# Seven rounds of four strips in two ring halves, and up to two light experts beside a heavy one

## The chip, the core and the metric

The kernel runs on one core of one Trainium2 chip. The metric is the device time of one execution in microseconds (us): the median of several runs. The profile is one execution recorded by the hardware profiler; all times below come from it or from the timed runs.

## What is computed

A two-layer decoder step over 256 prompt rows and 32 sample rows (288 tokens, model width 1024, float32). Layer 0 has attention, a recurrent mixer and a dense feed-forward block; layer 1 has a pooling mixer and a mixture of experts (MoE). The change touches the MoE alone:

```python
def swiglu(h, wg, wu, wd):
    return jnp.einsum('btf,fd->btd', jax.nn.silu(h @ wg) * (h @ wu), wd)

def moe_ffn(h, router_w, router_b, wg, wu, wd):
    logits = jnp.einsum('btd,de->bte', h, router_w).astype(f32) + router_b
    top_v, top_i = lax.top_k(logits, TOP_K)                      # TOP_K = 2
    gates = jax.nn.softmax(top_v, axis=-1)
    combine = jnp.einsum('btk,btke->bte', gates, jax.nn.one_hot(top_i, N_EXPERTS, dtype=f32))
    y = jnp.zeros(h.shape, f32)
    for e in range(N_EXPERTS):                                   # 8 experts
        y = y + combine[..., e:e + 1] * swiglu(h, wg[e], wu[e], wd[e]).astype(f32)
    return y.astype(h.dtype)
```

Each expert has gate and up weights of 1024 x 3584 and down weights of 3584 x 1024, 44 MB in all, so that 352 MB of weights come from memory for the 8 experts. The kernel does not compute every token with every expert: it sorts the 2 x 288 (token, expert) pairs by expert, and an expert sees only its own tokens.

## The kernel before, in words

**Strips and rounds.** The hidden width of an expert, 3584, is cut into 28 strips of 128. A round takes 7 strips (`ROUNDS, SUBS = 4, 7`), in two parts of 4 and 3 (`PARTS`), so an expert takes 4 rounds. The weights of a round lie in a ring of six places of 2 MB in SBUF: gate, up and down of the first part in three of them (2 MB each), of the second part in the other three (1.5 MB each). One round fills the whole ring. What the second part's three places leave over holds `xe_few` (the columns of the light expert's tokens), `sum_few` (its running sums) and the `plan`.

**Light and heavy.** An expert of at most 64 tokens (`HALF`) is light: `light_round` (L630) keeps 64 tokens stationary and streams the weights, 512 columns a matmul for four strips and 384 for three; gate and up results land in two halves of one bank, ACT applies silu, DVE multiplies, PE turns the product (`turn`), ACT copies it back, PE multiplies with down (`down`), and DVE adds the round's result to `sum_few`. A heavier expert is taken by `heavy_round` (L679): the weights are stationary and the tokens stream, 144 (`MID`) or 192 (`CAP`) columns a matmul, and the down results accumulate in four banks over all its rounds. At an expert's end the light sums are stored to `expert_rows` by ACT; heavy sums are turned (`heavy_rows`, L728) and stored after that.

**Order.** DVE makes the plan on the chip (`moe_plan`, L993): expert 0 comes first and alone, since its loads start before the plan is known; then each heavy expert is paired with a light one; what is left over comes alone at the end. A word per slot says what it holds (`slot_of_plan`, L732). Every engine has its own loop over the slots and over the 4 rounds of a slot; in a pair, a round of the heavy expert alternates with one of the light expert. With this input there are five light and three heavy experts, and the slots are: expert 0 (light) alone; a heavy one of CAP columns with a light one; a heavy one of MID columns with a light one, twice; a light one alone.

**Who waits for what.** SP issues the loads in `moe_round` (L897), six a round; each waits until PE has used up what lay in its place, as told by semaphores that PE raises (`moe_gate`, `moe_up`, `moe_down`). PE's program is `moe_tensor` (L924); the matmuls of light and heavy rounds are all issued by the helper `mm`, L1122. Between rounds PE's sequencer computes the round's number and the semaphore values that belong to it (L935 to L940), and branches over `held` (there is a heavy expert), `many` (it has CAP columns; `by_kind`, L917) and `light`. ACT's and DVE's loops are `scalar_items` (L773) and `vector_items` (L856). POOL waits for the last store and then gathers each token's two rows.

Of the kernel before, what the change touches and what calls it, by code (L numbers as in the profile page):

```python
# [267 lines left out]
ROUNDS, SUBS = 4, 7  # L268
PARTS = ((0, 4), (4, 3))
# [9 lines left out]
def build_program(nc, a, y_p, y_s, k_p, k_s, v_p, v_s, lf_p, lf_s, st_p, st_s, sh_p, sh_s, pool_p, pool_s):  # L279

    ctx = ExitStack()
    with ctx:
# [176 lines left out]
        NPLAN = ITEMS + 1  # L459
        plan = ring[0:1, 4 * SLOT + 3 * DC * P:4 * SLOT + 3 * DC * P + 4 * NPLAN + 8].bitcast(I32)  # L460
# [19 lines left out]
        yrow = Region(other).cut(2, D)  # L480
        xback = R.cut(3, D)
        sg = R.cut(2, 512)
        few = Region(other, R.at)
        eaT_few = few.cut(SUBS, HALF)
        ea = few.cut(2, 512)
        eaT = R.cut(8, CAP)
        assert few.at <= R.at
        assert R.at >= FF_END
# [41 lines left out]
        pairs = R.cut(1)  # L530
# [39 lines left out]
        def tile_source(g):  # L570
# [14 lines left out]
            if kind == "down":  # L585
# [5 lines left out]
        PLACES = {("gate", 0): 0, ("up", 0): SLOT, ("down", 0): 2 * SLOT,  # L591
                  ("gate", 1): 3 * SLOT, ("up", 1): 4 * SLOT, ("down", 1): 5 * SLOT}

        def moe_tile(kind, part):

            n = PARTS[part][1]
            v = ring[:, PLACES[kind, part]:PLACES[kind, part] + DC * P * n]
            return v.rearrange("p (c f) -> p c f", c=n if kind == "down" else DC)

        xe_few = ring[:, 3 * SLOT + DC * P * 3:3 * SLOT + DC * P * 3 + DC * HALF].rearrange("p (c t) -> p c t", c=DC)  # L600
        sum_few = ring[:, 3 * SLOT + DC * P * 3 + DC * HALF:4 * SLOT]

        def loaded(kind, part):

            return s(f"w_{kind}{part}")
# [24 lines left out]
        def light_round(pe, mm, R):  # L630

            B = banks.tiles

            def hidden(part, c0, c1):
                gate, up = moe_tile("gate", part), moe_tile("up", part)
                w = P * PARTS[part][1]
                b = B[part]
                for c in range(c0, c1):
                    m = mm(b[0:HALF, 0:w], xe_few[:, c, :], up[:, c, :], c == 0, c == DC - 1)
                    if c == DC - 1:  # L640
                        m.then_inc(s("moe_up"), 2)
                    m = mm(b[HALF:P, 0:w], xe_few[:, c, :], gate[:, c, :], c == 0, c == DC - 1)
                if c1 == DC:
                    m.then_inc(s("moe_gate"), 2)

            def turn(part):
                pe.wait_ge(*after("moe_act", 5 * R + 2 * part + 2))
                for j in range(PARTS[part][1]):
                    m = mm(B[TURN + part][:, HALF * j:HALF * (j + 1)], ea[0:HALF, part, P * j:P * (j + 1)],
                           ident[0:HALF, 0:HALF], True, True)  # L650
                m.then_inc(s("moe_turn"), 1)

            def down(part):
                pe.wait_ge(*after("moe_silu", 6 * R + 3 * part + 3))
                pe.wait_ge(loaded("down", part), 16 * R + 16)
                j0, n = PARTS[part]
                w = moe_tile("down", part)
                for j in range(n):
                    for p in range(2):
                        m = mm(B[TURN][HALF * p:HALF * (p + 1), :], eaT_few[:, j0 + j, :], w[:, j, 512 * p:512 * (p + 1)],  # L660
                               j0 + j == 0, j0 + j == SUBS - 1)
                        if part and j == n - 1 and p == 0:
                            m.then_inc(s("moe_acc"), 3)
# [3 lines left out]
            pe.wait_ge(loaded("gate", 0), 16 * R + 16)  # L667
            pe.wait_ge(loaded("up", 0), 16 * R + 16)
            hidden(0, 0, DC)
            pe.wait_ge(loaded("gate", 1), 16 * R + 16)  # L670
            pe.wait_ge(loaded("up", 1), 16 * R + 16)
# [7 lines left out]
        def heavy_round(pe, mm, R, k, heavy):  # L679

            B = banks.tiles

            def hidden(part):

                j0, n = PARTS[part]
                for p in range(2):
                    pe.wait_ge(*after("moe_act", 5 * R + (-2, 0, 1, 2)[2 * part + p]))
                    for half, kind in enumerate(("gate", "up")):
                        if p == 0:
                            pe.wait_ge(loaded(kind, part), 16 * R + 16)  # L690
                        w = moe_tile(kind, part)
                        for q in range(min(2, n - 2 * p)):
                            at = P * (2 * p + q)
                            for c in range(DC):
                                m = mm(B[2 * p + half][:, k * q:k * (q + 1)], w[:, c, at:at + P], xe[:, c, 0:k], c == 0, c == DC - 1)
                            if part + p + half + q == 0:
                                m.then_inc(s("moe_turn"), 2)
                        m.then_inc(s(f"moe_{kind}"), 1)

            def down(part):  # L700
                pe.wait_ge(*after("moe_act", 5 * R + 2 * part + 2))
                pe.wait_ge(loaded("down", part), 16 * R + 16)
                j0, n = PARTS[part]
                w = moe_tile("down", part)
                for c in range(DC):
                    for j in range(n):
                        m = mm(B[ACC + c // 2][:, k * (c % 2):k * (c % 2 + 1)], w[:, j, P * c:P * (c + 1)], eaT[:, j0 + j, 0:k],
                               False, j == n - 1)
                    if part and c % 2 and c < DC - 1:
                        m.then_inc(s("moe_acc"), 1)  # L710
                m.then_inc(s("moe_down"), 1)

            hidden(0)
            hidden(1)
            pe.wait_ge(s("acc_zero"), heavy + 1)
            down(0)
            down(1)

# [13 lines left out]
        def slot_of_plan(engine, i):  # L732
# [3 lines left out]
            for at, top in ((0, 1), (1, 1), (2, 1), (3, 1), (4, 15), (8, 15)):  # L736
# [3 lines left out]
        def take_tokens(act, i):  # L740

            held, _, _, both, x, _ = slot_of_plan(act, i)
            at = act.value_load(plan[0:1, bass.ds(x + COL * NPLAN, 1)], min_val=0, max_val=2 * N)
            act.activation(xe_few, xall[:, :, bass.ds(at, HALF)], ACT.Copy).then_inc(s("xe_ready"), 1)
            with act.If(held > 0):
                at = act.value_load(plan[0:1, bass.ds(x + both + COL * NPLAN, 1)], min_val=0, max_val=2 * N)
# [4 lines left out]
        def scalar_light(act, R):  # L751

            B = banks.tiles
            for part, (j0, n) in enumerate(PARTS):
                act.wait_ge(*after("moe_gate", 4 * R + 2 * part + 2))
                if part == 0:
                    act.wait_ge(*after("moe_act", 5 * R - 1))
                act.activation(sg[0:HALF, part, 0:P * n], B[part][HALF:P, 0:P * n], ACT.Silu).then_inc(s("moe_silu"), 2)  # L758
                act.wait_ge(*after("moe_turn", 2 * R + part + 1))
                act.wait_ge(*after("moe_down", 2 * R))  # L760
                act.activation(eaT_few[:, j0:j0 + n, :], B[TURN + part][:, 0:n * HALF].rearrange("p (j q) -> p j q", j=n),  # L761
                               ACT.Copy).then_inc(s("moe_silu"), 1)

        def scalar_heavy(act, R, k):

            B = banks.tiles
            for p in range(4):
                w = k * min(2, SUBS - 2 * p)
                act.wait_ge(*after("moe_gate", 4 * R + p + 1))
                act.wait_ge(*after("moe_act", 5 * R + (-2, 0, 1, 2)[p]))  # L770
                act.activation(sg[:, p % 2, 0:w], B[2 * (p % 2)][:, 0:w], ACT.Silu).then_inc(s("moe_silu"), 3 if p == 3 else 1)  # L771
# [2091 lines left out]
```

## Time and profile before

| | us |
|---|---|
| median of 3 runs | 1843.08 (1842.88 to 1846.43) |
| profiled execution, its own time | 1848.15 |
| span of the profiled execution | 1846.3 |
| PE busy | 1691.4 (92%) |
| MoE, from the first matmul of expert 0 to the last of the lone light expert | 791 to 1820 |
| DMA over the span | 260 GB/s mean |

PE is TensorE's matmul, PEld its weight load, DVE, ACT, POOL and SP the other engines; a name with q (PEldq, ACTq) is the sequencer of that engine. A share of busy time is a mean over stages with different limits, so the table by stage in the rows below says more than the share of the span.

### The profile page before, as it was taken

Reading aid. Unit: us, or ns where it says so; the run is one execution under the profiler, and the core shown is the slowest. Engines: PE = TensorE matmul, PEld = TensorE weight load, DVE = VectorE, ACT = ScalarE, POOL = GpSimd, SP = SyncE. Lnnn points to the kernel's source line nnn. Section 1 sums busy time; section 2 is a strip of 40 time slices with the busy share of each in tenths; the row PEclk is TensorE's granted clock in tenths of the full one; section 3 lists DMA queues with packets and bytes.
Section 4 is the critical chain, followed back from the end, with each engine's and each line's share of the span. In section 5 each row is a group of like instructions: output and inputs, shape, how many; then the busy total and the mean of one; then the engine's idle time right before and its main releaser. Section 6 shows DMA issues by size and latency. Waiting matters only on the chain.

```text
span 1846.3 us, 28143 instructions
## 1 busy us (share of the span) xinstructions
PE 1691.4 (92%) x11184; PEld 1249.5 (68%) x11185; DVE 363.8 (20%) x778; ACT 231.3 (13%) x458; POOL 91.0 (5%) x142
## 2 busy tenths in 40 slices
PE   5999799889999995987999999999999999999874
PEld 3677677667777774732779797797788679777321
DVE  2226754420111147500000000100000100001102
ACT  2113333210000013200100000000000100000001
POOL 4000510100000004000000000000000000000001
PEclk8999898899999997788999999999999999999987
DMA  9762333733565553069968879699999989999995
GB/s 340 264 219 91 97 100 77 270 120 106 214 228 205 205 206 114 1 249 386 394 235 313 304 255 351 242 352 359 339 345 371 342 320 368 358 348 342 391 389 196
DMA packets 234979, 480.25 MB, mean 260 GB/s; under 512 B 16320, under 2 KB 90436, under 8 KB 234772
## 3 DMA queue, kind: packets, MB, share of 16 engines
q1 hardware_dynamic: 229259, 470.46, 70.9%
q0 software_dynamic: 4080, 5.44, 1.0%
q10 hardware_dynamic: 1568, 3.34, 0.5%
q8 instruction: 52, 0.85, 0.2%
q14 instruction: 20, 0.16, 0.0%
HBM read 472.13 MB, written 7.44 MB: 260 GB/s over the span
## 4 chain that ended last, share of the span: by engine, by line
PE 81%; DMA 7%; DVE 5%; SPq 3%; issue 2%; ACT 1%; ACTq 0%; DVEq 0%
PE bank L1122 80%; DMA ring<-in_moe_w_up 5%; DMA ring<-in_ada_w 1%; SPq L2772 1%; SPq L2779 1%; SPq L2754 0%; DVE wide L2175 0%; DVE wide L2596 0%; DMA ring<-in_state_rwkv 0%; PE bank L728 0%; DVE ring L2458 0%; PE bank L1308 0%; ACT other L761 0%; PE bank L1781 0%; SPq L2803 0%
## 5 line engine op out<-in xcount | busy, mean ns | idle before, releaser
L1122 PE MATMUL bank<-wide,ring 128*128 128x144 f32 (+4 forms) x4560 | 699.5, 320 | 16.6 <-DVE wide L2187 9.3
L1122 PEld LDWEIGHTS bank<-wide,ring 128*128 128x128 f32 (+2 forms) x4560 | 620.9, 184 | 100.1 <-issue 31.9
L1122 PE MATMUL bank<-ring 128*64 128x512 f32 (+4 forms) x1824 | 292.7, 475 | 38.9 <-DMA ring<-in_moe_w_up 26.0
L1122 PE MATMUL bank<-other,ring 128*128 128x144 f32 (+3 forms) x1760 | 275.4, 324 | 0.0
L1122 PEld LDWEIGHTS bank<-other,ring 128*128 128x128 f32 (+1 forms) x1760 | 251.5, 187 | 24.1 <-issue 5.0
L1122 PEld LDWEIGHTS bank<-ring 128*64 128x64 f32 (+2 forms) x1824 | 118.9, 147 | 193.6 <-issue 187.5
L1122 PE MATMUL bank<-ring,other 128*64 128x512 f32 x560 | 128.0, 596 | 8.4 <-ACT other L761 8.4
L834 DVE TENSOR_TENSOR other<-other,bank 64x512 f32<-64x512 f32 (+1 forms) x40 | 24.5, 613 | 442.1 <-ACT other L758 442.1
L852 DVE TENSOR_TENSOR other<-other,bank 128x288 f32<-128x288 f32 (+3 forms) x48 | 21.4, 446 | 350.9 <-PE bank L1122 324.7
L1122 PEld LDWEIGHTS bank<-ring,other 128*64 128x64 f32 x560 | 38.4, 137 | 75.5 <-issue 64.3
L1122 PEld LDWEIGHTS bank<-const,other 64*128 64x128 f32 (+3 forms) x624 | 55.0, 166 | 33.6 <-issue 28.4
L758 ACT ACTIVATE other<-bank 64x512 f32<-64x512 f32 (+1 forms) x40 | 21.6, 541 | 393.7 <-PE bank L1122 381.7
L771 ACT ACTIVATE other<-bank 128x288 f32<-128x288 f32 (+3 forms) x48 | 19.3, 404 | 360.8 <-PE bank L1122 349.0
L1122 PE MATMUL bank<-const,other 64*128 64x64 f32 (+4 forms) x624 | 62.3, 264 | 0.3
L1810 ACT ACTIVATE other<-bank 128x512 f32<-128x512 f32 (+6 forms) x71 | 35.8, 528 | 178.8 <-PE bank L1122 146.1
L1122 PE MATMUL bank<-ring,silucT 128*32 128x512 f32 x384 | 48.3, 635 | 5.6 <-DMA ring<-in_ada_w 5.6
L2733 POOL TENSOR_TENSOR small<-const 128x1 f32<-128x1 f32 x1 | 0.2, 193 | 1075.7 <-DMA expert_rows<-ring 1075.7
L2553 DVE TENSOR_TENSOR other<-other,bank 128x288 f32<-128x288 f32 x22 | 10.0, 454 | 163.6 <-PE bank L1122 163.6
L2091 ACT ACTIVATE other<-bank 128x288 f32<-128x288 f32 x22 | 9.0, 411 | 217.3 <-PE bank L1122 217.3
L1122 PE MATMUL bank<-other 128*128 128x288 f32 (+3 forms) x128 | 33.4, 438 | 2.5 <-DVE other L977 1.5
L761 ACT ACTIVATE other<-bank 128x256 f32<-128x256 f32 (+1 forms) x40 | 14.3, 358 | 159.4 <-PE bank L1122 159.4
L1122 PE MATMUL bank<-wide,const 128*128 128x288 f32 (+1 forms) x82 | 27.6, 479 | 4.0 <-ACT wide L1827 2.2
(361 smaller groups left out, 861.9 us busy)
## 6 DMA issues: line engine op xcount, KB each, us to landing
ring<-in_moe_w_gate SPq DMA_DIRECT2D x32, 2048.0 KB, 8.1
ring<-in_moe_w_up SPq DMA_DIRECT2D x32, 2048.0 KB, 12.7
ring<-in_moe_w_down SPq DMA_DIRECT2D x32, 2048.0 KB, 16.7
ring<-in_ada_w SPq DMA_DIRECT2D x24, 2048.0 KB, 11.3
ring<-in_moe_w_gate SPq DMA_DIRECT2D x32, 1536.0 KB, 11.1
ring<-in_moe_w_up SPq DMA_DIRECT2D x32, 1536.0 KB, 14.8
ring<-in_moe_w_down SPq DMA_DIRECT2D x32, 1536.0 KB, 16.5
ring<-in_w_in SPq DMA_DIRECT2D x5, 2048.0 KB, 9.2
```

What stands on the lines that cost most here:

```text
L758: act.activation(sg[0:HALF, part, 0:P * n], B[part][HALF:P, 0:P * n], ACT.Silu).then_inc(s("moe_silu"), 2)
L761: act.activation(eaT_few[:, j0:j0 + n, :], B[TURN + part][:, 0:n * HALF].rearrange("p (j q) -> p j q", j=n), ACT.Copy).then_inc(s("moe_sil ...
L771: act.activation(sg[:, p % 2, 0:w], B[2 * (p % 2)][:, 0:w], ACT.Silu).then_inc(s("moe_silu"), 3 if p == 3 else 1)
L834: dve.tensor_tensor(ea[0:HALF, part, 0:P * n], sg[0:HALF, part, 0:P * n], B[part][0:HALF, 0:P * n], ALU.mult)\
L852: dve.tensor_tensor(eaT[:, 2 * p:2 * p + n, 0:k], sg[:, p % 2, 0:n * k].rearrange("p (c q) -> p c q", c=n), B[2 * (p % 2) + 1][:, 0:n * k] ...
L1122: return pe.matmul(out, lhsT, rhs, start=start, stop=stop, skip_group_check=True)
L1810: me.give(act.activation(out, in_, ACT.Copy), sem)
L2091: me.give(act.activation(ffsilu[:, n % 2, :], banks[f"gate{n}"][:, 0:N], ACT.Silu), s("silu_ready"))
L2553: do(TT(ffact[:, i % 2, n % 4, :], ffsilu[:, n % 2, :], banks[f"up{n}"][:, 0:N], ALU.mult), s("act_ready"))
L2733: me.step(pool.tensor_tensor(small[:, 50:51], ident[:, 0:1], ident[:, 0:1], ALU.add), s("pool_chain"))
L2772: return sp.value_load(pages[0:1, NPG * q + j:NPG * q + j + 1], min_val=0, max_val=a["cache_fox_k"].shape[1] - 1)
L2779: sp.dma_start(dst, src).then_inc(s(sem), 16)
```

## The change

- `ROUNDS, SUBS = 7, 4`: a round is 4 strips, with 2 MB each of gate, up and down. It takes three places of the ring, one half; the next round takes the other half. An expert takes 7 rounds.
- `LIGHTS = 2`: up to two light experts share a slot with a heavy one. A slot's rounds go heavy, light, light, heavy, and so on. The planner's pairing becomes one that gives each heavy expert a light one, and then a second one as far as there are any: with this input the slots are expert 0 alone, CAP heavy with two lights, MID heavy with one, MID heavy with one.
- Half and semaphore value of a round depend on its number `R`, known only on the chip: `by_place` on PE and SP branches on `R & 1` to one of two copies of the round's code.
- A load of round `R` waits for the end of the same kind in round `R - 2`.
- A light round's hidden product is two matmul groups of 256 columns instead of 512 and 384.
- `xe_few`, `sum_few` and `plan` move out of the ring, and there are two of the first two. ACT copies two lights' columns at each slot. A heavy expert's rows wait for the stores of up to two lights.

The core of the diff:

```diff
-ROUNDS, SUBS = 4, 7
-PARTS = ((0, 4), (4, 3))
+ROUNDS, SUBS = 7, 4
+LIGHTS = 2
...
+        def moe_tile(kind, odd):
+            at = SLOT * (3 * odd + KINDS.index(kind))
+            return ring[:, at:at + SLOT].rearrange("p (c f) -> p c f", c=SUBS if kind == "down" else DC)
...
         def take_tokens(act, i):
-            act.activation(xe_few, xall[:, :, bass.ds(at, HALF)], ACT.Copy).then_inc(s("xe_ready"), 1)
+            for l in range(LIGHTS):
+                at = act.value_load(plan[0:1, bass.ds(x + (l + COL * NPLAN), 1)], min_val=0, max_val=2 * N)
+                act.activation(xe_few[:, l], xall[:, :, bass.ds(at, HALF)], ACT.Copy).then_inc(s("xe_ready"), 1)
...
         def scalar_items(act):
-                        act.wait_ge(*after("rows_out", 32 * x + 32 * both))
+                        act.wait_ge(*after("rows_out", 32 * x + 32 * lights))
...
         def moe_round(...):
-                elif kind == "down":
-                    sp.wait_ge(*after("moe_down", 2 * R - 1 + part))
-                else:
-                    sp.wait_ge(*after(f"moe_{kind}", 4 * R - 2 + 2 * part))
+                else:
+                    sp.wait_ge(*after(f"moe_{kind}", 2 * R - 2))
...
         def moe_tensor(pe, mm):
+                def by_place(R, body):
+                    odd = pe.snap(R & 1, min_val=0, max_val=1)
+                    turn_ = pe.snap(16 * (R >> 1) + 16, min_val=16, max_val=8 * ROUNDS * ITEMS + 16)
+                    with pe.If(odd > 0):
+                        body(turn_, 1)
+                    with pe.Else():
+                        body(turn_, 0)
...
-                        turn = pe.snap(first + r * both, min_val=0, max_val=ROUNDS * ITEMS)
+                        first = pe.snap(ROUNDS * x + r * items, min_val=0, max_val=ROUNDS * ITEMS)
                         with pe.If(held > 0):
-                            by_kind(pe, many, lambda k: heavy_round(pe, mm, turn, k, heavy))
-                        with pe.If(light > 0):
-                            light_round(pe, mm, turn + both)
+                            by_place(first, lambda turn_, odd: by_kind(
+                                pe, many, lambda k: heavy_round(pe, mm, first, turn_, odd, k, heavy)))
+                        for l in range(LIGHTS):
+                            with pe.If(lights > l):
+                                R = pe.snap(first + held + l, min_val=0, max_val=ROUNDS * ITEMS)
+                                by_place(R, lambda turn_, odd: light_round(pe, mm, R, turn_, odd, l))
...
         def moe_plan(dve, do):
-            do(TT(pairs, pairs, upper[:, 0:1], ALU.min))
-            do(STT(seat, rank, pairs, rank, ALU.min, ALU.add))
...
+            do(TT(one, wide_, both, ALU.min))
+            do(TT(two, both, one, ALU.subtract))
+            do(TT(two, two, wide_, ALU.min))
+            do(TT(both, one, two, ALU.add))
+            do(STT(seat, rank, one, rank, ALU.min, ALU.add))
+            do(STT(seat, rank, two, seat, ALU.min, ALU.add))
...
```

**On PE, from the end of a light round back to the next heavy round.** The names: `bank` is PSUM, `ring` the weights, `other` and `wide` the tokens' side; an ISA or REGISTER_ALU row is work of the sequencer alone, `x5` counts matmuls. Before, the last down group and the way back:

```order
L1122 MATMUL bank<-ring,other 64x512 [waits w_down1,moe_silu]
L1122 MATMUL bank<-ring,other 64x512 x5
L943 UNCONDITIONAL_BRANCH
L935 REGISTER_ALU
L935 COMPARE_AND_BRANCH
```

Before, on PE at the loop's top, up to the first matmul of a heavy round (CAP columns):

```order
L938 REGISTER_ALU
L938 ISA
L941 COMPARE_AND_BRANCH [waits out_dve,out_act]
L919 REGISTER_ALU x2
L919 COMPARE_AND_BRANCH
L687 REGISTER_ALU x2
L687 ISA
L687 REGISTER_ALU
L687 ISA
L690 ISA [waits moe_act]
L1122 MATMUL bank<-wide,ring 128x192 [waits w_gate0]
```

After, the last down group and the way back:

```order
L1138 MATMUL bank<-ring,other 64x512 [waits moe_silu]
L1138 MATMUL bank<-ring,other 64x512 x3
L919 UNCONDITIONAL_BRANCH
L924 REGISTER_ALU
L924 COMPARE_AND_BRANCH
```

After, the top up to the first matmul of a heavy round (CAP columns, odd half):

```order
L929 COMPARE_AND_BRANCH [waits out_dve,out_act]
L917 REGISTER_ALU x2
L917 ISA
L917 REGISTER_ALU
L917 COMPARE_AND_BRANCH
L898 REGISTER_ALU x2
L898 COMPARE_AND_BRANCH
L677 ISA
L680 ISA [waits moe_act]
L1138 MATMUL bank<-wide,ring 128x192 [waits w_gate1]
```

The last down group has four matmuls instead of six, the branch on the half (L917) stands ahead of the one on the width (L898), and some of the register work of the round itself is gone.

**On SP, the loads of one round.** Before, the first loads of a round of a lone expert (behind the pairs' code):

```order
L909 ISA
L915 ISA [waits moe_gate]
L915 DMA ring<-in_moe_w_gate 128x8x512
L915 DMA ring<-in_moe_w_up 128x8x512 [waits moe_up]
L909 REGISTER_ALU
L915 ISA [waits moe_gate]
L915 DMA ring<-in_moe_w_gate 128x8x384
L915 DMA ring<-in_moe_w_up 128x8x384 [waits moe_up]
L907 ISA
L915 DMA ring<-in_moe_w_down 128x4x1024 [waits moe_down]
```

After, one round, in the copy for one half of the ring:

```order
L1115 COMPARE_AND_BRANCH
L888 REGISTER_ALU
L894 ISA [waits moe_gate]
L894 DMA ring<-in_moe_w_gate 128x8x512
L894 DMA ring<-in_moe_w_up 128x8x512 [waits moe_up]
L894 ISA [waits moe_down]
L894 DMA ring<-in_moe_w_down 128x4x1024
L1115 UNCONDITIONAL_BRANCH
```

Three loads of 2 MB a round stand where six of 2 and 1.5 MB stood, behind a branch on the half.

## Rows read from the trace of the kernel before

**Rows 1.** Busy time by stage: start:end, us, busy, PE clock, DMA share, GB/s

```profile
core 0: us, PE busy (x) PEld busy (x) DVE busy (x) ACT busy (x) POOL busy (x), PEclk, DMA share, GB/s
791.00:895.20 104.20, 87.47 (x424) 35.30 (x424) 7.66 (x12) 9.31 (x18) 0.00 (x0) 0.93 0.94 350
895.20:1205.90 310.70, 302.88 (x1784) 252.92 (x1784) 19.73 (x36) 18.70 (x38) 0.00 (x0) 1.00 0.81 295
1205.90:1459.90 254.00, 249.05 (x1784) 198.55 (x1784) 18.12 (x36) 17.32 (x38) 0.00 (x0) 1.00 0.97 351
1715.50:1820.10 104.60, 88.89 (x424) 36.09 (x424) 6.97 (x11) 7.91 (x18) 0.00 (x0) 0.92 0.98 367
```

**Rows 2.** Timeline of PE: start, us, form, count, [idle before <-what ended it]

```profile
841.47 13.11 PE L1122 MATMUL bank<-ring 128*64 128x512 f32 x56 [5.77 <-DMA ring<-in_moe_w_up]
895.24 36.66 PE L1122 MATMUL bank<-wide,ring 128*128 128x192 f32 x224 [2.96 <-issue]
953.00 10.96 PE L1122 MATMUL bank<-ring 128*64 128x512 f32 x56 [2.90 <-issue]
...
1768.61 13.74 PE L1122 MATMUL bank<-ring 128*64 128x512 f32 x56 [5.80 <-DMA ring<-in_moe_w_up]
```

**Rows 3.** Timeline of PE: one heavy and one light round of the CAP pair

```profile
973.82 36.67 PE L1122 MATMUL bank<-wide,ring 128*128 128x192 f32 x224
1010.32 18.36 PE L1122 MATMUL bank<-other,ring 128*128 128x192 f32 x112
1028.62 10.96 PE L1122 MATMUL bank<-ring 128*64 128x512 f32 x56
1039.50 1.10 PE L1122 MATMUL bank<-const,other 64*128 64x64 f32 x8
1040.54 1.51 PE L1122 MATMUL bank<-ring 128*64 128x384 f32 x8
1041.88 3.60 PE L1122 MATMUL bank<-ring,other 128*64 128x512 f32 x16
1045.41 0.88 PE L1122 MATMUL bank<-const,other 64*128 64x64 f32 x6
1046.71 2.80 PE L1122 MATMUL bank<-ring,other 128*64 128x512 f32 x12 [0.42 <-ACT other L761]
1049.43 36.67 PE L1122 MATMUL bank<-wide,ring 128*128 128x192 f32 x224
```

**Rows 4.** Timeline of PE: a MID pair's light end, and its next heavy round

```profile
1265.39 2.79 PE L1122 MATMUL bank<-ring,other 128*64 128x512 f32 x12 [0.42 <-ACT other L761]
1268.12 27.71 PE L1122 MATMUL bank<-wide,ring 128*128 128x144 f32 x224
1295.66 13.88 PE L1122 MATMUL bank<-other,ring 128*128 128x144 f32 x112
1309.48 2.79 PE L1122 MATMUL bank<-ring 128*64 128x512 f32 x12
```

**Rows 5.** Timeline of PE: from the CAP pair to the next pair

```profile
1201.82 1.96 PE L728 MATMUL bank<-const,wide 128*128 128x128 f32 x16 [1.09 <-DVE ring L842]
1205.95 6.27 PE L1122 MATMUL bank<-wide,ring 128*128 128x144 f32 x49 [2.17 <-issue]
```

**Rows 6.** Sequencer rows by line, light-to-heavy boundary, then all branches: ns min/median/max

```profile
L935 PEldq COMPARE_BRANCH  x1: 214/214/214, 971.2 to 971.2; - x1
L690 PEldq FUSED_REGOPS  x1: 37/37/37, 973.1 to 973.1; - x1
L919 PEldq COMPARE_BRANCH  x20: 67/210/4827, 894.4 to 1708.2; - x20
L941 PEldq COMPARE_BRANCH  x20: 67/72/3828, 786.1 to 1790.4; - x20
```

**Rows 7.** Timeline, all engines: row stores after the last MID pair, and at the end

```profile
1709.78 0.60 PE L1122 MATMUL bank<-ring,other 128*64 128x512 f32 x2
1714.09 1.17 ACTq L817 DMA_DIRECT2D expert_rows<-ring  x2
1722.19 0.39 ACTq L793 DMA_DIRECT2D expert_rows<-other  x1
...
1817.26 2.79 PE L1122 MATMUL bank<-ring,other 128*64 128x512 f32 x12 [0.42 <-ACT other L761]
1821.68 1.16 ACTq L817 DMA_DIRECT2D expert_rows<-ring  x2
1824.69 0.19 POOL L2733 TENSOR_TENSOR small<-const 128x1 f32<-128x1 f32 x1 [1075.67 <-DMA expert_rows<-ring]
```

**Rows 8.** DMA issues of 1708 to 1730 us: KB each, us to landing

```profile
expert_rows<-other ACTq DMA_DIRECT2D x1, 512.0 KB, 6.8
```

**Rows 9.** Timeline: an operation of DVE's plan, and PE behind the plan

```profile
756.44 0.17 DVE L1011 TENSOR_SCALAR low<-low 128x8 f32<-128x8 f32 x1
766.71 1.33 PE L1122 MATMUL bank<-other 128*128 128x288 f32 x2 [0.47 <-DVE other L977]
```

**Rows 10.** The page's GB/s in 40 slices of 46.2 us

```profile
GB/s 340 264 219 91 97 100 77 270 120 106 214 228 205 205 206 114 1 249 386 394 235 313 304 255 351 242 352 359 339 345 371 342 320 368 358 348 342 391 389 196
```

More of the change, by code:

```diff
@@ L677, in light_round, with heavy_round @@
             down(1)
-        def heavy_round(pe, mm, R, k, heavy):
+        def heavy_round(pe, mm, R, turn_, odd, k, heavy):
             B = banks.tiles
[L683 to L704, printed above, removed]
@@ L705, in down @@
+            pe.wait_ge(s("acc_zero"), heavy + 1)
+            pe.wait_ge(loaded("down", odd), turn_)
+            w = moe_tile("down", odd)
+            for p in range(2):
+                pe.wait_ge(*after("moe_act", 5 * R + 2 * p + 2))
                 for c in range(DC):
[L706 to L709, printed above, removed]
+                    for j in range(2 * p, 2 * p + 2):
+                        m = mm(B[ACC + c // 2][:, k * (c % 2):k * (c % 2 + 1)], w[:, j, P * c:P * (c + 1)], eaT[:, j, 0:k],
+                               False, j == SUBS - 1)
+                    if p and c % 2 and c < DC - 1:
@@ L766, in scalar_heavy @@
             B = banks.tiles
[L767 to L771, printed above, removed]
+            for p in range(2):
+                act.wait_ge(*after("moe_gate", 2 * R + p + 1))
+                act.wait_ge(*after("moe_act", 5 * R))
+                act.activation(sg[:, p, 0:2 * k], B[2 * p][:, 0:2 * k], ACT.Silu).then_inc(s("moe_silu"), 3)
         def scalar_items(act):
@@ L776, in scalar_items, with sums_out @@
             with act.Fori(0, ITEMS) as i:
-                held, many, light, both, x, heavy = slot_of_plan(act, i)
-                def sums_out(k):
+                held, many, lights, x, heavy = slot_of_plan(act, i)
+                def sums_out(k, R):
                     for j in range(2):
@@ L859, in vector_items, with sums_out @@
             with dve.Fori(0, ITEMS) as i:
-                held, many, light, both, x, heavy = slot_of_plan(dve, i)
-                def sums_out(k):
+                held, many, lights, x, heavy = slot_of_plan(dve, i)
+                def sums_out(k, R):
                     for j in range(2):
@@ L931, in moe_tensor @@
             with pe.Fori(0, ITEMS) as i:
-                held, many, light, both, x, heavy = slot_of_plan(pe, i)
-                with pe.If(held + light > 0):
+                held, many, lights, x, heavy = slot_of_plan(pe, i)
+                def by_place(R, body):
[5 more added lines that the diff above has]
+                        body(turn_, 0)
```

261 lines of the change are left out of this document (139 added, 122 removed).

## The prediction

> **What bounds the kernel now.** I read the table by stage first [rows 1]. It shows two kinds of stage. In the pairs PE is busy for 302.9 of 310.7 us and for 249.1 of 254.0 us at full clock: TensorE sets their time. Expert 0 and the lone light expert at the end have PE busy for 87 and 89 of 104 us, the DMA share is 0.94 and 0.98, and both take 104 us although their matmuls are those of any light expert. The timeline of PE says why: at the head of their rounds it waits 5.8 us for a load of up weights [rows 2]; such waits stand at 841 and 1769 us and again one round later. These two stages are bound by the weights' stream. Then I read one heavy and one light round in a pair [rows 3, 4]: every group begins when the one before ends, but for 0.42 us at the second copy of the light round, so a pair is a sum of PE's groups. A light round takes 1049.43 - 1028.62 = 20.81 us, a CAP heavy round 1028.62 - 973.82 = 54.80 us, a MID heavy round 1309.48 - 1268.12 = 41.36 us.
>
> **The change, part by part.** The sum is made against the profiled execution's own time, 1848.15 us; the median of the runs is 5.07 us lower, and the same sum is taken from it.
>
> *The lone light expert goes into the CAP group.* Its stage of 104.6 us goes, and the step into it, which cost about as much as the one from the first pair to the second: from the end of the first pair's last matmul at about 1200.7 us to 1205.95 us, 5.3 us [rows 5]. What stays is its PE time. A new light round, from starts in [rows 3]: 56 records of 256 columns instead of 32 of 512 and 24 of 384 (14,336 for 25,600 columns: 10.88 x 0.56 = 6.1 us), half of the first turn 0.5, the last eight hidden records 0.9, down 3.53 / 2 = 1.8, second turn and its copy 0.9, second down 2.72 x 8/12 = 1.8: 12.0 us, and I take 12.2, since less work stands between a turn and the copy it waits for. Seven rounds are 85.4 us. 85.4 - 104.6 - 5.3 = **-24.5 us**. The loads allow it: a CAP turn of heavy, light, light (31.4 + 12.2 + 12.2 us and its boundaries) needs 18.9 MB in some 58 us, 325 GB/s, and a MID turn 12.6 MB in 38 us, 330 GB/s; the page's slices of the stages that load without a pause are 389 and 391 GB/s [rows 10].
>
> *The other three lights in groups.* 85.4 instead of 4 x 20.81 = 83.2 us each: **+6.3 us** (the copy is waited for 7 times, not 4). *The heavies*: 7 x 31.3 us for 4 x 54.80 and 7 x 23.6 for 4 x 41.36 is the same work; +0.5 each for more turns of the loop, **+1.5**.
>
> *Expert 0.* It stays bound by the stream, which now cannot start its third round before the first has left a half. I give **+2.3 us**, bounds 0 and +8. The plan's part of it can be counted: 11 more operations of DVE in one chain, each 0.17 us [rows 9] and about 0.2 from start to start. PE's first gather of tokens stands behind the plan on DVE, and ACT's copy of the tokens behind that. That is 2.2 us, wholly on PE's path and partly hidden by the stream.
>
> *The boundary from a light round to a heavy one.* This is the step that decides the sign. PE's sequencer issues the last down group, and while that runs it goes back to the loop's top, computes the round's number and takes its branches. Before, it reaches L935 at 971.2 and the last register operation ahead of the matmul, L690, at 973.1 us [rows 6], with its taken branches at 0.21 us and others at 0.07: 2.0 us, and some 0.3 for the branch that leaves the light round. The last down group has 12 records, 2.7 us [rows 3, 4], so PE sees none of it: the heavy round at 973.82 and the one at 1268.12 start with no idle time. After, that group has 8 records: 1.8 us of cover. The path has one more branch (on the half), less arithmetic in the round and one more ahead of it. By the order's rows and the trace's spacing of 0.1 us for a register operation and 0.2 to 0.3 for a taken branch I get 2.4 us in the CAP group, whose rounds go through both copies, and 3.0 in the MID groups, where a heavy round always lies in the even half and so takes the second way at both branches. PE is idle for the difference: 0.6 us at 6 boundaries and 1.2 us at 12, **+18 us**. Bounds: 0, if the path is no longer than the cover (the nearest row that bears on it is the zero in [rows 4], at a longer cover), and 27 us if every boundary costs 1.5. From light to light and from heavy to light the cover is longer than the path, since about nine register operations stand there.
>
> *First passes through the new code.* PE has four bodies of a light round where it had one, and four of a heavy round where it had two. In the trace the first entry into a body far off is seen: a branch at L919 took 4.83 us and one at L941 3.83 us, of 20 each, the medians being 0.21 and 0.07 [rows 6], and PE was idle for 2.96 us ahead of the first heavy round and 2.90 ahead of the first light round behind it [rows 2]. Later rounds show none. The CAP group alone now enters two heavy and four light bodies for the first time. I count three more such entries than before, **+9 us**, bounds 0 and +18. The Trainium skill (Runtime: NRT & Kernel Launch, Instruction fetch mechanics) says that a taken branch beyond a window of two fetched pages always waits for a fetch, and that PE's instruction memory is a queue of 2048 instructions. By the first statement every turn of the loop before should have stalled; the trace does not agree, with 18 of 20 branches at each of the two lines far shorter. The second is weighed among the rivals.
>
> *Steps between groups.* Two are left, and each has a longer first path: **+1.8 us** for both.
>
> *The end.* Before, the last group is a light expert: its last matmul ends at 1820.05, its stores are issued at 1821.68, and POOL goes on at 1824.69, 4.6 us later [rows 7]. After, the last group holds a heavy expert, and the heavy rows wait for the lights' stores to land. That end was seen in the middle of the trace: the last matmul ends at 1710.38, ACT issues the light stores at 1714.09 and the heavy store at 1722.19 [rows 7], which takes 6.8 us to land [rows 8]: 18.6 us beside a busy stream. With the queue empty the light stores land sooner, as at the end of before, 2.3 to 3 us after issue: 3.7 + 0.6 + 2.4 + 1.5 to the heavy stores at 8.2, and 4 to 5 us to the landing: 13 us against 4.6, **+8.4**. Bounds +5 and +14.
>
> Sum: -24.5 + 6.3 + 1.5 + 2.3 + 18 + 9 + 1.8 + 8.4 = +22.8 us. The profiled execution would take 1870.9 us, and the median 1843.08 + 22.8 = 1866 us. The uncertain terms together carry about -14 and +16 of likely error: 1852 to 1882 is the forecast's own range.
>
> **The rivals.**
> *The boundary is covered.* If the register work of a boundary fits into the 1.8 us, and the first entries are fetched ahead as later ones are, 27 us fall from the sum: -4.2, or 1839 us. For it: no idle time shows at any such boundary before [rows 3, 4], and the round's own register rows get fewer. Against it: 2.0 us of the path are measured at their old length [rows 6], already longer than the new cover. If just the boundary is covered by half, the sum is about +14, 1857 us, inside the forecast's range.
> *The code of the CAP group does not stay on the chip.* A turn of its loop runs through two halves of a heavy body in alternate turns and four light bodies in alternate pairs. Counting two records and two weight loads for a matmul from the order, a heavy body has about 390 instructions of PE and a light body about 180; the loop with all bodies has some 2,300, where before, without the heavy body of the other width, it had some 1,550. If the stalls that only first entries showed come back at each turn, at two far jumps of 2.9 us a turn [rows 2], six further turns cost about 35 us, and the steps of the MID groups some 6 more: 1866 + 41 = 1907 us. The 2048 instructions that the Trainium skill names in that section lie between the two counts, which speaks for this rival; that the other copies are skipped speaks against it. No row of before shows a loop longer than that.
> *The half ring stalls.* A round's loads wait for the round two before. For expert 0 it could cost more than I gave, up to 8 us; in groups the loads of a heavy round have the end of one light round and the whole of another, about 18 us, for gate and up, 4.2 MB, which at 389 GB/s take 10.8 us. In a MID turn DMA is busy for 33 of 38 us. If it stalls even so, by the 5.8 us of [rows 2] in every other of 21 turns, +60 and 1926 us. Or the planner puts no second light in: then the lone stage stays, +24, 1890 us.
>
> **How the numbers follow.** Forecast (boundary idle in the main, first entries small or large) 0.52; boundary and entries covered 0.17; code not resident 0.24; stalls, or the plan not as said, 0.07. About 0.2%, 3.7 us, is what can be told from no change here. The covered case at 1839 lies on the edge: 0.10 of its 0.17 is faster by more than that and 0.07 the same; the forecast's lower tail gives another 0.05 to the same. So faster 0.10, same 0.12, slower 0.78. The range takes in the forecast, most of the second rival and the upper end of the first: 1843 to 1908.
>
> **What would show it.** In the profile after: no lone light stage, and the MoE ending at about 1834 us in its span; in the timeline of PE, light rounds of 12.2 us and heavy rounds of 31.4 and 23.7; ahead of the first group of a heavy round in MID groups an idle time of about 1.2 us put down to issue, and 0.6 in the CAP group; idle times near 3 us at first entries alone; the last heavy store landing some 13 us after the last matmul. Wrong, if those boundary gaps are under 0.3 us (then 1839 to 1848), if gaps of 3 us or more come back in each turn of the CAP group (then about 1907), or if idle time in groups is ended by loads of the ring.

## The result: 2266 us, 23% slower, and the profile after

The changed kernel takes 2265.72 us (median of 3 runs, 2257.11 to 2267.36) against 1843.08 us: a ratio of 1.2274, 95% interval 1.2221 to 1.2326. Slower was forecast, at 1866 us with a range up to 1908; the measured time lies 358 us beyond that. The profiled execution took 2257.11 us, with a span of 2255.3 us: 409.0 us more than the span before.

Four lines of the page after: the span, the engines' busy time, PE's queue of instruction fetches (queue; packets, MB, share), and the chain by engine.

```profile
span 2255.3 us, 31036 instructions
PE 1752.9 (78%) x12144; PEld 1370.8 (61%) x12145; DVE 379.8 (17%) x828; ACT 242.4 (11%) x515; POOL 91.0 (4%) x142
q8 instruction: 224, 3.67, 0.8%
PE 71%; issue 17%; DVE 5%; DMA 2%; SPq 2%; ACT 1%; ACTq 1%; DVEq 0%
```

The chain has 17% "issue": time in which PE waited for nothing that the profile shows. Before, it was 2%. And q8 brought 224 packets of instructions for PE; before, it brought 52.

The table by stage: expert 0, the CAP group, and the two MID groups (columns as in [rows 1]).

```profile
793.40:905.40 112.00, 90.83 (x616) 53.59 (x616) 10.60 (x21) 11.96 (x31) 0.00 (x0) 0.93 0.88 333
905.40:1387.80 482.40, 409.29 (x2592) 331.57 (x2592) 32.97 (x64) 29.96 (x77) 0.00 (x0) 0.93 0.78 288
1387.80:1813.30 425.50, 270.29 (x1976) 229.06 (x1976) 20.75 (x43) 19.72 (x49) 0.00 (x0) 0.81 0.61 218
1813.30:2218.20 404.90, 267.45 (x1960) 227.38 (x1960) 19.40 (x41) 17.12 (x47) 0.00 (x0) 0.82 0.52 189
```

The lone stage is gone, as the change says. But a MID group takes 425 and 405 us where a MID pair took 254 [rows 1], PE is idle for a third of it, and DMA has gone from a share of 0.97 to 0.61 and 0.52. Of PE's idle time in the three groups none is ended by a load. One turn of a MID group, in the timeline of PE:

```profile
1476.20 6.26 PE L1138 MATMUL bank<-ring,other 128*64 128x256 f32 x56
1482.40 0.66 PE L1138 MATMUL bank<-const,other 64*128 64x64 f32 x4
1482.98 2.80 PE L1138 MATMUL bank<-ring,other 128*64 128x256 f32 x16
1485.71 0.66 PE L1138 MATMUL bank<-const,other 64*128 64x64 f32 x4
1486.73 1.94 PE L1138 MATMUL bank<-ring,other 128*64 128x512 f32 x8 [0.37 <-ACT other L745]
1509.48 18.87 PE L1138 MATMUL bank<-wide,ring 128*128 128x144 f32 x128 [20.81 <-issue]
```

The light round is done at 1488.7, and the heavy round begins 20.8 us later. In [rows 4] nothing stood there. The branches of PE's sequencer in the two MID groups (count, ns min/median/max) fill that gap:

```profile
L933 PEldq COMPARE_BRANCH  x28: 77/2444/7875, 1414.3 to 2213.8; - x28
L924 PEldq COMPARE_BRANCH  x13: 74/7442/7597, 1435.2 to 2161.0; - x13
L917 PEldq COMPARE_BRANCH  x41: 77/308/4612, 1414.9 to 2213.5; - x41
L898 PEldq COMPARE_BRANCH  x15: 232/3097/5694, 1381.9 to 2174.0; - x15
```

Of 14 turns, 12 to 14 have each of these: the jump over the second light expert (L933, up to 7.9 us), the jump back to the loop's top (L924, up to 7.6), the one over the odd half (L917, up to 4.6) and the one over the CAP body (L898, up to 5.7, most near 3.1). A branch of PE is 0.07 to 0.4 us otherwise. That is what only first entries had shown before [rows 6].

### The profile page after: what moved, and what is told of

It is laid out like the page before. It is cut to its first block, busy times and chain, and to the rows that moved or that the text cites. A ratio compares the mean times of both kernels' runs of the same rounds, so it can differ in the third digit from the quotient of the medians.

```text
span 2255.3 us, 31036 instructions
## 1 busy us (share of the span) xinstructions
PE 1752.9 (78%) x12144; PEld 1370.8 (61%) x12145; DVE 379.8 (17%) x828; ACT 242.4 (11%) x515; POOL 91.0 (4%) x142
## 4 chain that ended last, share of the span: by engine, by line
PE 71%; issue 17%; DVE 5%; DMA 2%; SPq 2%; ACT 1%; ACTq 1%; DVEq 0%
PE bank L1138 70%; DMA ring<-in_ada_w 1%; DMA ring<-in_moe_w_up 1%; SPq L2788 1%; SPq L2795 1%; DVE other L826 1%; SPq L2770 0%; ACT other L745 0%; DVE wide L2191 0%; DVE wide L2612 0%; PE bank L711 0%; DMA ring<-in_state_rwkv 0%; DVE ring L2474 0%; PE bank L1797 0%; PE bank L1324 0%
## 5 line engine op out<-in xcount | busy, mean ns | idle before, releaser
L1138 PE MATMUL bank<-wide,ring 128*128 128x144 f32 (+4 forms) x4560 | 747.7, 334 | 344.4 <-issue 335.1
L1138 PEld LDWEIGHTS bank<-wide,ring 128*128 128x128 f32 (+2 forms) x4560 | 666.9, 196 | 436.6 <-issue 370.7
L1138 PE MATMUL bank<-ring,other 128*64 128x256 f32 (+1 forms) x2800 | 394.4, 434 | 50.4 <-issue 31.3
L1138 PEld LDWEIGHTS bank<-ring,other 128*64 128x64 f32 x2800 | 205.6, 140 | 184.7 <-issue 96.0
L835 DVE TENSOR_TENSOR other<-other,bank 128x288 f32<-128x288 f32 (+1 forms) x42 | 20.5, 488 | 728.5 <-PE bank L1138 728.5
L818 DVE TENSOR_TENSOR other<-other,bank 64x256 f32<-64x256 f32 x70 | 28.9, 413 | 461.0 <-ACT other L742 461.0
L754 ACT ACTIVATE other<-bank 128x288 f32<-128x288 f32 (+1 forms) x42 | 18.3, 437 | 686.6 <-PE bank L1138 686.6
L742 ACT ACTIVATE other<-bank 64x256 f32<-64x256 f32 x70 | 26.6, 380 | 463.2 <-PE bank L1138 463.2
L826 DVE TENSOR_TENSOR other<-other,bank 128x512 f32<-128x512 f32 x30 | 20.6, 688 | 104.0 <-PE bank L1138 104.0
L745 ACT ACTIVATE other<-bank 128x128 f32<-128x128 f32 x70 | 19.4, 277 | 159.6 <-PE bank L1138 159.6
L1138 PEld LDWEIGHTS bank<-other 128*128 128x128 f32 (+2 forms) x128 | 22.6, 207 | 15.0 <-DVE other L969 3.9
L1138 PE MATMUL bank<-ring 64*64 64x64 f32 (+3 forms) x544 | 30.2, 266 | 0.0
```

The lines of the kernel that those rows point to most:

```text
L742: act.activation(sg[0:HALF, part, 0:256], B[part][HALF:P, 0:256], ACT.Silu).then_inc(s("moe_silu"), 2)
L745: act.activation(eaT_few[:, 2 * part:2 * part + 2, :], B[TURN + part][:, 0:2 * HALF].rearrange("p (j q) -> p j q", j=2), ACT.Copy).then_in ...
L754: act.activation(sg[:, p, 0:2 * k], B[2 * p][:, 0:2 * k], ACT.Silu).then_inc(s("moe_silu"), 3)
L818: dve.tensor_tensor(ea[0:HALF, part, :], sg[0:HALF, part, 0:256], B[part][0:HALF, 0:256], ALU.mult)\
L826: dve.tensor_tensor(sum_few[:, l, :], sum_few[:, l, :], B[TURN][:, :], ALU.add).then_inc(s("moe_act"), 1)
L835: dve.tensor_tensor(eaT[:, 2 * p:2 * p + 2, 0:k], sg[:, p, 0:2 * k].rearrange("p (c q) -> p c q", c=2), B[2 * p + 1][:, 0:2 * k].rearrange ...
```

## The experiments

Theory: PE keeps only so much of its code, and a loop longer than that fetches code again in each turn. I count four instructions of PE for a matmul (two records, two weight loads) and one for a register row of the order. There are two nested loops: over the rounds, and around it the one over the slots. Rivals: the stalls belong to the number of bodies that are jumped over, to the registers' work for the half of the ring, or to the loads.

### The same code in two shorter loops

PE alone is changed: the branch on the width goes outside the loop over the rounds.

```diff
-                    with pe.Fori(0, ROUNDS) as r:
...
-                            by_place(first, lambda turn_, odd: by_kind(
-                                pe, many, lambda k: heavy_round(pe, mm, first, turn_, odd, k, heavy)))
+                    def rounds(k):
+                        with pe.Fori(0, ROUNDS) as r:
...
+                                by_place(first, lambda turn_, odd: heavy_round(pe, mm, first, turn_, odd, k, heavy))
...
+                    by_kind(pe, many, rounds)
```

> The changed kernel, its computation untouched: PE's branch on the width of the heavy expert (CAP or MID) moves out of the loop over the rounds, so there are two loops, one for each width. Counting four instructions of PE to a matmul, each loop has about 1,540 instructions where the one loop of the changed kernel has about 2,330; PE's program as a whole grows by 750. Theory (a loop that is longer than what PE keeps of its code fetches code again in every turn): the branches of 3 to 7.5 us go, but for first entries, some 400 us come back, and the time is what the other terms of the prediction give, 1866 us, 1840 to 1885. Rival (the stalls belong to far jumps or to the number of bodies, or to the registers' work for the half of the ring): the long branches stay in every turn, 2200 us or more.

Measured: 1931.04 us (1926.94 to 1933.77), 1.0463 of the kernel before (1.0445 to 1.0481). 335 us came back, with not a row of work taken away and PE's program 750 instructions longer. It is above the expected range, and the timeline of PE says where the rest stands: from the CAP group to the first MID group and its first two turns.

```profile
1320.03 1.96 PE L711 MATMUL bank<-const,wide 128*128 128x128 f32 x16 [1.09 <-DVE other L826]
1342.39 18.70 PE L1141 MATMUL bank<-wide,ring 128*128 128x144 f32 x128 [20.39 <-issue]
...
1387.74 18.21 PE L1141 MATMUL bank<-wide,ring 128*128 128x144 f32 x128 [6.42 <-issue]
...
1426.76 15.94 PE L1141 MATMUL bank<-wide,ring 128*128 128x144 f32 x128 [0.57 <-issue]
```

From the third turn on, the boundary costs 0.57 us. The change of slot still costs 20.4 us where [rows 5] have 2.17: the loop over the slots, with both loops in it, has some 3,240 instructions. Whether that is its cause was still to be shown.

### The kernel before, with code that never runs

```diff
                         with pe.If(light > 0):
                             light_round(pe, mm, turn + both)
+                        with pe.If(heavy > 9):
+                            light_round(pe, mm, turn + both)
```

Once, twice or three times, and half of one; `heavy` is never above 3 here.

> The kernel before, with one more copy of the light round in PE's loop over the rounds, behind a condition that never holds. The loop grows from about 1,600 to about 1,830 instructions of PE. Theory (loop longer than what PE keeps): it still fits, 1843 us, 1840 to 1853. Rival (every further body that is jumped over costs): some 1 to 3 us in each of 20 turns, 1863 to 1903 us.

> The kernel before with two such copies that never run: about 2,050 instructions of PE in the loop, and waits beside them. Theory: on the edge; either as with one copy, 1843 us, or part of the stalls of three copies, up to 2100 us. Rival (each body jumped over costs): twice the cost of one copy.

> The kernel before with three such copies that never run: about 2,270 instructions of PE in the loop, near the 2,330 of the changed kernel. What is computed, loaded and waited for is that of the kernel before. Theory (loop longer than what PE keeps): branches of 3 to 7.5 us in every turn, two to four of them, 10 to 20 us of idle time in each of 12 turns of pairs and some in the 8 turns of lone experts: 1980 to 2150 us. Rival (the changed kernel's stalls come of its ring halves, its registers or its planner): 1843 us, at most 1850.

> The kernel before with half a copy of the light round that never runs: about 1,720 instructions of PE in the loop, between 1,600 (1844 us) and 1,830 (1989 us). Theory (a sharp edge, once the loop no longer fits): either 1844 us, 1840 to 1853, or one long branch of 6 to 7.5 us in a part of the turns, 1890 to 1990 us. Rival (the cost grows evenly with length): about half of the 145 us, 1916 us.

| kernel | loop over rounds | loop over slots | q8 packets | us |
|---|---|---|---|---|
| before | 1,600 | 1,765 | 52 | 1843 |
| with half a copy | 1,720 | 1,885 | 66 | 1865 |
| with one copy | 1,825 | 1,990 | 120 | 1989 |
| with two | 2,050 | 2,215 | 161 | 2097 |
| with three | 2,275 | 2,440 | 174 | 2143 |
| the change | 2,325 | 2,485 | 224 | 2266 |

(One run each for those with copies.) Three copies that never run cost 300 us: the half ring, its registers, the planner and the loads are not needed for the effect. I had expected one copy to fit; it costs 145 us, more than the rival's 20 to 60. The jump back to the loop's top (L935) and the jump over the unused copy (L945) say where: first L935 in the CAP pair, then L935 in the two MID pairs, then L945 over the whole MoE.

```profile
L935 PEldq COMPARE_BRANCH  x4: 67/209/224, 971.9 to 1198.5; - x4
L935 PEldq COMPARE_BRANCH  x8: 76/7558/7638, 1266.2 to 1845.7; - x8
L945 PEldq COMPARE_BRANCH  x20: 208/272/383, 807.5 to 1958.0; - x20
```

By the starts in the timelines the two MID pairs take 327.5 and 325.3 us instead of 254.0 and 255.6: 143 us, and so the whole of the loss. The CAP pair and the lone experts turn in the same loop of 1,825 instructions, and behind the first entries none of their branches is long. So the theory in its plain form, a fetch in each turn of any loop that is too long, does not hold: the way that a turn takes through the loop counts as well. With two copies the CAP pair's turns have long branches too. Why its turns are free with one was not found.

With half a copy, whose loop over the rounds is 1,720, the time of 1865 us lies in none of the ranges given for it, and the branches are these over the whole MoE (L948 is the jump over the half copy),

```profile
L938 PEldq COMPARE_BRANCH  x20: 67/208/226, 807.2 to 1834.5; - x20
L934 PEldq COMPARE_BRANCH  x10: 76/208/6326, 886.5 to 1844.1; - x10
L922 PEldq COMPARE_BRANCH  x20: 67/208/6084, 890.4 to 1721.3; - x20
L948 PEldq COMPARE_BRANCH  x20: 208/210/232, 806.8 to 1834.1; - x20
```

L938, the loop over the rounds, never stalls; L934, the loop over the slots, of 1,885 instructions, stalls twice, behind the two MID pairs, and L922 once at the entry behind the first of them. These three waits make 18.7 us, about what this version is longer. So loops of 1,765 instructions and fewer turn without fetching, and from 1,825 on turns of the MID pairs don't. The rival by which each body jumped over costs some 1 to 3 us falls with the rows of L945 and L948: the jump over the unused code takes 0.2 to 0.4 us.

### The grouping without the longer code

Rounds of 7 strips in a full ring, as before, with the new planner and two lights in a slot; once with one body of the light round for both lights (ACT copies the next light expert's tokens behind each light round), once with a body for each.

```diff
-                        with pe.If(light > 0):
-                            light_round(pe, mm, turn + both)
+                        with pe.Fori(0, LIGHTS) as l:
+                            with pe.If(lights > l):
+                                light_round(pe, mm, ...)
```

> The grouping of the change alone, in code as short as before: two lights beside a heavy expert by the new planner, but rounds of 7 strips that fill the ring, as before, and one light body on PE for both lights (ACT copies the next light expert's tokens into the one xe_few behind each light round). The loop has about 1,600 instructions of PE, as before. Theory (code length is what failed; the terms for the lone light expert and the end hold): the lone stage of 104.6 us and the step of 5.3 go, 4 x 20.8 = 83.2 us come, the end costs 8.4 more, the plan 2.2: 1844 - 26.7 + 10.6 = 1828 us, 1820 to 1838. Rival (two lights in a row cannot be fed through a full ring: 11 MB a round of 20.8 us, the loads wait for the round before): some 5 to 8 us in each of 4 turns, 1848 to 1860 us. Rival (grouping itself costs beyond code): over 1870 us.

> The same grouping and rounds, but a body of the light round for each of the two lights, as the change has it: about 1,825 instructions of PE in the loop, as in the kernel before with one unused copy (1989 us, 145 over before). Theory: long branches in the turns of the pairs again, 1950 to 2030 us. Rival (it is bodies that never run that cost, or the loop's length doesn't matter with work in it): within 10 us of the version with one body.

With one body (loops of 1,600 and 1,760): 1843.70 us, ratio 0.9992 (0.9983 to 1.0001), 52 packets on q8. With two bodies (1,825): 1989.22 us and 120 packets, the time and the packets of the kernel before with one unused copy (1988.86 us, 120). Nearly the same work differs by 145 us through the length of the loop, and here too the long branches behind the first entries stand in the MID pairs alone.

The shorter one missed its own forecast of 1828. The timeline of PE in its CAP group shows one turn's second light round and the next heavy one:

```profile
975.02 7.09 PE L1162 MATMUL bank<-ring 128*64 128x512 f32 x32 [0.26 <-DMA ring<-in_moe_w_up]
983.42 4.09 PE L1162 MATMUL bank<-ring 128*64 128x384 f32 x24 [1.32 <-DMA ring<-in_moe_w_up]
...
997.72 2.54 PE L1162 MATMUL bank<-wide,ring 128*128 128x192 f32 x14 [0.28 <-DMA ring<-in_moe_w_gate]
```

About 1.9 us a turn are waits for loads; that rival was right in kind, though smaller than its 5 to 8, and 1843.70 lies below its range. From the first heavy round to the last light one's end this kernel takes 915.1 us, before took 924.8 (895.24 to 1820.05): 9.7 us saved of the 26.7, and the end gives 7.3 back. Of the 17 us that are missing the waits for loads are some 7.5; most of the rest lies in the first turns of two groups and was not followed up. Grouping alone is worth nothing here that can be measured.

### Code that fits, with the whole change

Heavy rounds of one width take half the heavy bodies out; the same in the kernel before gives the partner.

```diff
-            with engine.If(many > 0):
-                body(CAP)
-            with engine.Else():
-                body(MID)
+            body(CAP)
```

> The changed kernel with heavy rounds of one width only: every heavy expert goes with CAP = 192 columns, so that the MID bodies leave the code of every engine. PE's loop over the rounds has about 1,540 instructions and, unlike the version with two loops (1931 us), the loop over the slots around it has only some 1,620, so that both should fit. The two MID experts take longer: 7 x 7.6 us each for PE, some +105 us. Theory (the 87 us that the version with two loops still lost are code fetched anew at each change of slot): 1931 - 80 + 105 = 1956 us, 1940 to 1970, and within 1% of the kernel before with the same width. Rival (they come of something else at the change of slot, the planner, the stores, the copies): 1931 + 105 = 2036 us.

> The partner of that run: the kernel before with heavy rounds of CAP = 192 columns only. The two MID experts take 4 x (54.80 - 41.36) = 53.8 us more each: 1844 + 107.5 = 1951 us, 1945 to 1957. What the change is worth with code that fits is the ratio of the two: 0.998 by the sum without the terms for the code (-4 us), up to 1.01 if a light-to-heavy boundary costs 0.6 us and more at the 19 places.

The change 1974.61 us (1970.12 to 1977.92), the partner 1950.06 us (1947.91 to 1950.71, as expected). The change is 5 us above its range and far below the rival's 2036; the two differ by 24.6 us, 1.26%, a little more than the 1% expected at most, so the change loses even with code that fits. The branches on half (L914) and the jumps back to the loop's top (L921) behind the first turn of the CAP group, in the change:

```profile
L914 PEldq COMPARE_BRANCH  x70: 67/169/286, 969.0 to 1940.7; - x70
L921 PEldq COMPARE_BRANCH  x21: 67/209/227, 969.5 to 1941.3; - x21
```

No branch is over 0.29 us, though most of the 70 go over a body, and most of those at L921 back over the whole loop. And with a loop over slots of 1,620 the change of slot is short again:

```profile
1306.52 1.94 PE L1135 MATMUL bank<-ring,other 128*64 128x512 f32 x8 [0.37 <-ACT other L745]
1309.55 1.96 PE L711 MATMUL bank<-const,wide 128*128 128x128 f32 x16 [1.09 <-DVE other L826]
1313.46 22.74 PE L1135 MATMUL bank<-wide,ring 128*128 128x192 f32 x128 [1.94 <-issue]
```

The next heavy round begins behind 1.94 us of idle time where the version with two loops had 20.39, so those 20 us were code too.

The stages of the change with one width (expert 0, CAP group, the other two), then of its partner (expert 0, the three pairs, the lone light expert):

```profile
793.90:904.90 111.00, 90.65 (x616) 53.38 (x616) 10.60 (x21) 11.98 (x31) 0.00 (x0) 0.93 0.89 334
904.90:1313.40 408.50, 393.63 (x2592) 315.07 (x2592) 32.96 (x64) 30.01 (x77) 0.00 (x0) 0.99 0.88 327
1313.40:1630.50 317.10, 308.11 (x1976) 267.19 (x1976) 22.34 (x43) 20.82 (x49) 0.00 (x0) 0.99 0.79 290
1630.50:1942.70 312.20, 306.14 (x1960) 265.44 (x1960) 20.30 (x40) 17.30 (x45) 0.00 (x0) 0.99 0.69 256
```

```profile
787.60:894.00 106.40, 89.00 (x424) 36.60 (x424) 7.66 (x12) 9.30 (x18) 0.00 (x0) 0.92 0.94 349
894.00:1202.90 308.90, 304.46 (x1784) 253.78 (x1784) 19.73 (x36) 18.67 (x38) 0.00 (x0) 0.99 0.81 294
1202.90:1510.10 307.20, 302.81 (x1784) 252.17 (x1784) 19.73 (x36) 18.69 (x38) 0.00 (x0) 1.00 0.80 290
1510.10:1817.90 307.80, 302.81 (x1784) 252.16 (x1785) 19.73 (x36) 17.28 (x38) 0.00 (x0) 1.00 0.80 290
1817.90:1922.50 104.60, 90.08 (x424) 36.28 (x424) 6.97 (x11) 7.90 (x18) 0.00 (x0) 0.90 0.98 368
```

## Why the prediction was wrong, by its own steps

**The step that failed is the one on code.** "Later rounds show none" was read off a loop that fits, and carried to a loop that doesn't. The second rival named the mechanism, at 0.24 and +41 us; it was the case, at some +380. Three things in it were off. Its price took 2.9 us for a far jump, the idle time that [rows 2] leave behind a cover, instead of the 3.8 and 4.8 us of the branch itself in [rows 6]; in the change, jumps follow one another with no matmul between, each at 2.8 to 7.9 us. Its count took two a turn in the CAP group and next to none in the MID groups; a MID turn has four, since it jumps over the second light and the CAP body. The CAP group lost 74 us (482.4 against 408.5 with one width), where the rival had 35, and the MID groups, where it had 6, most of the rest. And its comparison was mislabelled: the 1,550 given for the loop before "without the heavy body of the other width" is the loop with both (1,600 by the order). So nothing in the kernel before showed that skipped copies do not count, which the prediction held against this rival. The statement of the Trainium skill (Runtime: NRT & Kernel Launch, Instruction fetch mechanics) that PE's instruction memory holds 2048 instructions pointed the right way, but the runs put the longest loop that turns without fetching in all its turns lower, between 1,765 and 1,825 by my count. Its other statement, that a taken branch beyond two pages always waits for a fetch, does not hold here while the loop fits: the jump back over the 1,540 instructions takes 0.23 us at most (the row of L921 above).

**Where the 409 us went,** by spans: 2255.3 with the loop over the rounds too long; 1931.9 with two loops, so **323 us** for that; of the 85.6 us left over the 1846.3 before, the pair with one width gives 27.1 us to the change itself (1976.0 and 1948.9), so some **59 us** for the loop over the slots, of 3,240 instructions in the version with two loops. The last figure is a difference over two widths, not measured by itself; the CAP group, which has one width in both, shows 17.9 us of it (426.4 against 408.5). Some 40 of the 323 are not idle time but a slower clock behind it: PE is busy for 409.3, 270.3 and 267.5 us in the three groups after and for 394.4, 257.7 and 254.7 in the version with two loops, in the same work.

**The other steps,** by the pair with one width, held as a sum: +22.8 us predicted, 24.6 measured between medians and 27.1 between the spans. (Two slips of the prediction change nothing in this: three times 85.4 - 83.2 is 6.6, not 6.3, and at each of the two lines 19 of 20 branches were short, not 18.)
- *Lone light expert.* In the CAP group of the change with one width, the six turns behind the first take 56.2 us each (971.41 to 1308.45). Seven such and the step out of the group, 5.0, are 398.2 us against the 308.9 + 110.1 of the pair and of the lone stage with its step: -20.8, where the terms for this group make -18.3 (-24.5, 2.1 for its other light, 0.5, and 3.6 for boundaries). But the group's first turn takes 66.5, so that -10.5 us was left: that is the "first passes" term, predicted +9 in all, and here +10 in this one group.
- *Light round and boundary.* 12.47 us for 12.2, and 0.56 us of idle time at a MID boundary for 1.2, 0.3 or none in the CAP group for 0.6. The boundary, which I took for the step that decides, is worth about 8 us, not 18: the sequencer's path was over-estimated. The two MID groups together are +19.4 us; predicted +21.4 by their terms.
- *Expert 0* +10.9 for +2.3, beyond the bound of 8: three first entries of 2.6 to 6.2 us fall into it, or just ahead of it, where the partner has one of 3.5. That little queued work covers them is likely, but not shown.
- *The end* +7.2 for +8.4.
- *The half ring* never stalled a group: no idle time in the groups of the changed kernel is ended by a load, as was worked out.

So the "covered" rival at 1839 did not come about either: with the loops' code stalls away, the change still costs 1.3% at this one width.

## What to carry to other kernels

Count an engine's instructions in each loop, with all branches of its body, before a change that adds copies of code, and keep the count against the longest loop in the same kernel that is known to turn freely; code that never runs counts like code that does. Which turns then pay depends on the way they take through the loop, so read the branches' own rows turn by turn. When a loop may not fit, price its far jumps by the branch's own duration, one after the other, not by the idle time that a covered one left. A branch that is fixed for many turns belongs outside the loop, but the loop around it has to fit as well.

## What the runs showed of the hardware

- On PE, loops up to about 1,765 instructions turned without fetching. At about 1,825, MID turns waited at two jumps each, 6.1 to 7.6 us a jump, and the CAP and lone turns of the same loop did not. The cost came at once, 145 us in two MID pairs at the first step, and not in proportion to the length.
- A branch that waits for its code took 2.4 to 7.9 us here; one that finds it took 0.07 to 0.4 us, whatever it jumped over within the loop.
- The longer of these waits also cost speed. Behind 20.8 us of idle PE, the granted clock of the next 2.8 us of matmuls was 0.50, the lower level of 1.2 GHz, and the first hidden group took 18.87 us; with 0.57 us idle ahead of it, it took 15.94. Behind the 2.90 us of [rows 2] the light group kept its 10.96 us of [rows 3]. Those 2.8 us of the changed kernel, by the columns of [rows 1]:

```profile
1509.50:1512.30 2.80, 2.80 (x12) 2.80 (x13) 0.00 (x0) 0.00 (x0) 0.00 (x0) 0.50 0.03 6
```
